# Attention stage of a hybrid layer: reciprocals one item earlier, and another order for SyncE's loads

**Trace summary.** One profiled execution on the slowest core, in us unless ns is written; L12 is line 12 of the kernel. 1 busy time (PEld: TensorE's weight loads), 2 busy tenths in 40 slices (PEclk: granted clock), 3 DMA queues, 4 the chain that ended last, 5 costly groups with the idle time before them and its releaser, 6 DMA issues.

```text
span 374.4 us, 6430 instructions; the slowest of 8 cores (369.4 to 374.4 us)
## 1 busy us (share of the span) xinstructions
PE 357.7 (96%) x2420; PEld 294.6 (79%) x2420; DVE 205.4 (55%) x454; ACT 169.5 (45%) x359; POOL 99.2 (26%) x95
## 2 busy tenths in 40 slices
PE   7889999999999999999999999999969979999996
PEld 7757668888888888888888888877858768778885
DVE  2565446885646623879325766543758766423422
ACT  3344325573445433526436713454668876512200
POOL 2100001341220220072350630008348969100000
PEclk9999999999999999999999999999999998999999
DMA  7998982369777277855539136314566972603022
GB/s 215 300 340 311 289 249 90 97 151 198 160 139 151 73 196 192 260 169 168 168 119 305 58 121 201 113 50 118 143 193 198 262 212 74 225 3 112 30 105 92
DMA packets 40543, 62.26 MB, mean 166 GB/s; under 512 B 17584, under 2 KB 22192, under 8 KB 39488
## 3 DMA queue, kind: packets, MB, share of 16 engines
q1 hardware_dynamic: 40512, 61.85, 56.6%
HBM read 57.29 MB, written 6.85 MB: 171 GB/s over the span
## 4 chain that ended last, share of the span: by engine, by line
PE 72%; issue 11%; POOL 8%; DMA 6%; SPq 1%; DVE 1%; ACT 0%; POOLq 0%; ACTq 0%
PE banks L317 20%; PE banks L318 20%; PE banks L319 20%; POOL bias L571 7%; DMA mod_blocks<-w_mod 6%; PE banks L880 2%; PE banks L715 2%; PE banks L670 2%; PE banks L630 2%; PE banks L857 1%; POOL w_a L554 1%; PE banks L820 1%; PE banks L683 1%; PE banks L843 1%; SPq L358 0%
## 5 line engine op out<-in xcount | busy, mean ns | idle before, releaser
L317 PE MATMUL banks<-act_hi,w_a 128*128 128x512 f32 x160 | 63.5, 397 | 0.0
L318 PE MATMUL banks<-act_lo,w_a 128*128 128x512 f32 x160 | 62.4, 390 | 0.0
L319 PE MATMUL banks<-act_hi,w_a 128*128 128x512 f32 x160 | 62.3, 390 | 0.0
L1237 DVE TENSOR_TENSOR w_a<-w_raw,w_a 128x512 fp32r<-128x512 f32 x52 | 35.1, 704 | 38.2 <-ACT w_a L969 37.9
L969 ACT ACTIVATE w_a<-w_raw 128x512 fp32r<-128x512 f32 x64 | 38.5, 628 | 36.9 <-DMA w_raw<-weights 23.9
L317 PE MATMUL banks<-w_a,act_hi 128*128 128x512 f32 x96 | 38.4, 400 | 1.3 <-DVE act_lo L1340 1.3
L571 POOL TENSOR_TENSOR bias<-mask,bias 128x440 f32<-128x440 f32 x32 | 35.9, 1135 | 13.1 <-DMA bias<-bias_tables 13.0
L318 PE MATMUL banks<-w_a,act_hi 128*128 128x512 f32 x96 | 37.4, 390 | 0.0
L319 PE MATMUL banks<-w_a,act_lo 128*128 128x512 f32 x96 | 37.4, 390 | 0.0
L535 POOL TENSOR_TENSOR h_rstd<-h_meansq,minus_half 128x8 f32<-128x8 f32 x14 | 23.9, 1711 | 50.0 <-DVE h_meansq L1279 49.9
L1522 DVE CUSTOM_DVE_ANT_0 scores<-banks,bias 128x696 f32<-128x696 f32 x32 | 28.0, 879 | 15.0 <-PE banks L843 9.3
(11 more groups left out here) (136 smaller groups left out, 664.1 us busy)
## 6 DMA issues: line engine op xcount, KB each, us to landing
w_raw<-weights SPq DMA_DIRECT2D x72, 256.0 KB, 4.0
mod_blocks<-w_mod SPq DMA_DIRECT2D x8, 1024.0 KB, 11.2
bias<-bias_tables SPq DMA_DIRECT2D x32, 220.0 KB, 4.4
w_gate<-w_gate SPq DMA_DIRECT2D x8, 512.0 KB, 5.7
x_t<-x_rows SPq DMA_DIRECT2D x6, 512.0 KB, 6.2
x_cols<-x_columns SPq DMA_DIRECT2D x6, 512.0 KB, 8.3
v_win<-v_rows SPq DMA_DIRECT2D x12, 240.0 KB, 4.8
v_rows<-v_sb SPq DMA_DIRECT2D x30, 80.0 KB
```

What stands on the lines that cost most here:

```text
L317: nc.tensor.matmul(bank, left[0], right[0], start=first, stop=False)
L318: nc.tensor.matmul(bank, left[0], right[1], start=False, stop=False)
L319: return nc.tensor.matmul(bank, left[1], right[0], start=False, stop=last)
L1237: nc.vector.tensor_tensor(w[:, 1, :], raw[n % RAW][:], w[:, 0, :].bitcast(F32), ALU.subtract).then_inc(w_split, 1)
```

**Timings so far.**

| before | |
|---|---|
| time, median of 3 | 376.22 us (375.75 to 377.9) |
| the profiled execution: time, span of its slowest core | 376.22 us, 374.4 us |
| spans of the 8 cores | 369.4 to 374.4 us |
| busy, of that span: PE, DVE, ACT, POOL | 96%, 55%, 45%, 26% |
| a bias load, 220 KB: issue to landing, median | 4.4 us |

**Reference program.**

```python
def neighborhood_attention(q, k, v, k_ctx, v_ctx, rpb):
    # windows of 8 x 16 grid positions, plus all 256 context keys, in one softmax
    ...
    s_lat = jnp.einsum('brqhd,brjkhd->brhqjk', qg, kw) * scale + bias[None]
    s_lat = jnp.where(in_win[:, None, :], s_lat, NEG_INF)
    s_ctx = jnp.einsum('brqhd,bchd->brhqc', qg, k_ctx) * scale
    ...
    out = out / denom[..., None]

out_a = chunk_sgu(a_u, a_v, a_g, ...)
out_b = neighborhood_attention(q, k, v, ck, cv, rpb).reshape(B, L, D_B) * jax.nn.silu(b_g)
mix = jnp.concatenate([out_a, out_b], axis=-1) @ w_out
new_x = x + gate * mix
```

**Patch.**

1. VectorE inverts a group's sums, and ScalarE spreads the reciprocals, after the first item of the next group rather than after the second.
2. TensorE transposes the reciprocals behind the probabilities of that pair's first item rather than ahead of them, and still in front of the values.
3. In SyncE's order the value loads of a group stand behind the biases of its items 0, 2, 3, 4 (before 0, 1, 2, 3), the mask behind item 6 (before item 2), the weights behind items 6, 9, 11, 13 and 22, 25, 28, 30 (before 6 to 9 and 20 to 23). Numbers of weights count over all 32 items.
4. The values of group 1 overwrite the gated branch's operands: each of the four loads now waits for its own channel group (`outa_made` at 1, 2, 3, 4), where the first one waited for all four.

```diff
+LATE_LOADS, LAST_LOADS = (6, 9, 11, 13), (22, 25, 28, 30)
+VALUES_AT, MASK_AT = (0, 2, 3, 4), 6
...
-    late_loads = {BRING + 2 + k: NIN + HALF + k for k in range(HALF)} | {2 * H + 4 + k: NIN + KT + k for k in range(RAW)}
+    late_loads = ({t: NIN + HALF + k for k, t in enumerate(LATE_LOADS)}
+                  | {t: NIN + KT + k for k, t in enumerate(LAST_LOADS)})
...
-                elif g == 1 and j == 0:
-                    sp.wait_ge(outa_made, GROUPS)
+                elif g == 1:
+                    sp.wait_ge(outa_made, j + 1)
...
-                if g and h < LC:
-                    load_values(g, h)
-                if h == 2 and 1 < g + 1 < NG:
+                if g and h in VALUES_AT:
+                    load_values(g, VALUES_AT.index(h))
+                if h == MASK_AT and 1 < g + 1 < NG:
                     load_mask(g + 1)
...
+                if u > 1:
+                    turn_probs(2 * u - 2)
                 if u > PAIRS and u % PAIRS == 1:
                     turn_denominators(u // PAIRS - 1)
-                if u > 1:
-                    turn_probs(2 * u - 2)
...
-                if t > H and t % H == 1:
+                if t >= H and t % H == 0:
                     spread_reciprocals(t // H - 1)
...
-                if t > H and t % H == 1:
+                if t >= H and t % H == 0:
                     invert(t // H - 1)
```

**After the run.** The kernel now needs 1.2% less time.

| | before | after |
|---|---|---|
| time, median | 376.24 us (6 runs) | 371.75 us (371.58 to 372.65, 6 runs) |
| ratio to before, 95% interval | | 0.9877 (0.9856 to 0.9899) |
| spans of the 8 cores | 369.4 to 374.4 us | 366.3 to 369.9 us |
| core 7: first transposition of probabilities to first output product | 65.48 us | 58.09 us |
| median core: the same stretch | 61.4 us | 58.0 us |

The kernel became 1.2% faster. The whole of it lies in the attention: what follows it takes the same 48.2 us on every core, and the attention starts between 256.9 and 259.7 us in both kernels.

What follows compares the result with a forecast made beforehand. TensorE was taken to bound the attention, its 7.9 us of waits being winnable; 2.1 + 1.3 + 1.5 + 0.9 = 5.8 us, of which 4.2 off 376.22 gave 372.0 us, between 369.2 and 375.2 in 8 cases of 10.

Steps and rivals of the forecast that it cites:

- Late biases at group 1: Attention, group 1: SyncE's held value load and crowded loads delay biases; TensorE's 2.12 us idle before the scores should go, 2.1 us.
- Late biases at group 3: Attention, group 3: TensorE waits of 1.4 and about 1.2 us; loads of items 24 to 28 still crowd, half counted, 1.3 us.
- The reciprocals: Attention: TensorE's waits for the spreading of reciprocals, 1.5 us over three groups, should all go.
- The clock: After group 3's waits the granted clock was 0.91 over 20 us, about 1.8 us; half counted with shorter pauses, 0.9 us.
- What would be lost again: Of 5.8 us only 4.2 count: some becomes waits for the next bias, and another core may become the slowest.
- The way to the other side: Later value and weight loads crowd biases of items 25 to 31: two more 2.12 us waits, 2.1 us won, about 378.4 us.

**Why the prediction was right.**

The forecast was 372.0 us, 4.2 us below the kernel before; 371.75 us were measured, 4.5 below. The main cause of it is the way SyncE issues its loads, the separate waits for the gated branches and the new places in its order: with these two edits alone the kernel took 372.42 us (4 runs, ratio 0.9862, 0.9803 to 0.992) and 373.35 us on another chip (0.992, 0.9895 to 0.9945), while the reciprocals alone left it at 375.61 us (0.997, 0.9934 to 1.0006).

- **Late biases at group 1, 2.1 us expected on the slowest core: right.** The wait of 2.12 us is gone on that core, core 7. With nothing but the four separate waits for the gated branches the kernel took 374.10 us and no core waited there any more. SyncE issues in order, so one wait for four branches had also held the biases behind it, which needed none of them. The Trainium skill, "DMA: Bandwidth & Descriptors", section "Anatomy of one DMA — SWDGE (gpsimd) path", says that "DMA engines do not wait on semaphores" and that a wait is spent on the issuing sequencer. The trace agrees for SyncE's queue: after a weight load issued at 260.69 us nothing was issued until 265.80.
- **Late biases at group 3, half of 2.6 us expected: right in size, not in the way.** Half of these waits was expected to stay in place. On core 7 both, of 1.39 and 1.17 us for the biases of items 24 and 25, went to nothing, and new ones of 0.67 and 0.46 us came for those of items 28 and 29, so that 1.4 us were won in sum. That half was won is in part luck. It is the new places in SyncE's order that remove the first two: with them alone the kernel took 374.16 us and no core waited more than 0.4 us at group 3; with only the separate waits the median core still waited 1.7 us there.
- **The reciprocals, 1.5 us that "should all go": right only with the loads.** The step failed in that it stood in the sum as a term of its own. Alone, this part took its waits to 0 and the waits at group 1 rose from 1.3 to 2.3 us on the median core, and that kernel's timeline shows TensorE, past the transposes without a wait, standing 1.51 us for a bias 4 us later. Beside the loads, its part is 1.45 us of attention on the median core (59.45 to 58.0), with 2.4 us of waits removed, and how much of it reaches the time of the slowest core is not settled (373.35 and 372.66 us, with overlapping intervals of the ratios).
- **The clock, 0.9 us: too small.** Core 7's attention without its waits fell from 59.0 us (65.48 - 6.48) to 57.0 (58.09 - 1.13), by 2.0 us, and the granted clock from 300 to 320 us rose from 0.91 to 1.00, which is 1.8 us of the 20. With the pauses for the biases of items 24 and 25 gone the whole loss went, not half of it. The Trainium skill, "TensorE: Matmul & The Clock Gate", section "HAM oscillation — how this bites in real kernels", has the rule that waits for DMA between bursts of matmuls bring the clock down to half and make the next burst run at that speed. In the page's example each of these waits is about 3 to 5 us long; the trace agrees that the clock falls to half and that the work behind it is slow, with pauses that are shorter: with only the separate waits changed, a core with pauses of 1.51, 1.18 and 0.29 us ran at 0.50 for some 6 us behind them. But another core of that execution kept 1.00 behind pauses of 0.61, 1.19 and 0.28 us, so the gain holds for the core it was read from and not for every one.
- **What would be lost again, 1.6 us (5.8 less 4.2): the size was near, the place was not.** On core 7 the attention shortened by 7.4 us, not 5.8, but it began 1.8 us later than in the profiled execution of before (259.24 against 257.41 us; over the cores these starts lie between 256.9 and 259.7 us in both kernels), and another core, core 3, became the slowest, with 369.9 us. New waits for a bias were expected here too; they are 1.1 us on core 7, and the 7.4 us are what is left after them. That the forecast came within 0.3 us is in part luck.
- **The core it was read from was not the usual one.** Core 7 had the longest attention by 3.8 us. In 25 further runs of the kernel before, the slowest core was 0, 2, 3, 5 or 6, and never 7. The other cores won what the median core did, 3.4 us (61.4 to 58.0), 1.45 us of it by the reciprocals. The metric takes the slowest core, so reading it there was right for the time, but it made the reciprocals look like the smaller share for every core.
- **The way to the other side,** value and weight loads that crowd the last biases, is there, but small. Before, no core waited for a bias after that of item 25; in the changed kernel five of eight do, for 0.4 to 1.2 us, where two waits of 2.12 us were feared. On core 7 the bias of item 28 was issued at 302.05 us, between value loads and a weight load, and GpSimd, after 0.95 us of standing, started on it only at 308.58 us.

**What to carry to other kernels.**

Where one queue issues all loads in order, look at the first load behind each wait: a wait that one load needs holds every load behind it, and the one that is missed is often a small one with a near deadline, as the bias here. Spread bulk loads with a late deadline between those with a near one, and split a wait for several parts into one for each. A wait removed on the busiest engine is worth its length only if what that engine needs next is there already: fix the supply first, or measure both together.

**What the runs showed of the hardware.**

A short stall of TensorE can cost nearly as much again in clock, but does not always. In the kernel with only the separate waits, three pauses of 3.0 us in sum on one core were followed by some 6 us at a granted clock of 0.50. That core's attention took 64.6 us; without its waits of 4.5 us it was 60.1 us, where the three cores of the same execution with late waits of 0.4 us or less had 57.4 to 57.9, and this core was the slowest. Two other cores of it, with late waits of 1.6 and 1.8 us, kept the full clock and had 57.2 and 57.1 us. One of them paused for 0.61, 1.19 and 0.28 us; a third core paused for 0.62, 1.18 and 0.30 us and did fall to 0.50. What decides between them is open. The same 220 KB bias load took from 2.7 to 7.6 us to land in the attention of the kernel before (medians of the eight cores 4.4 to 4.8 us); with both load edits it was 2.7 to 6.5 us (3.7 to 4.3 us). That the loads queued around it make the difference is argued from this, not shown for a single load.
